# Combining the two softmax maps with the ratio of their factors, and turning with a diagonal matrix

## The diff under test

Before, VectorE multiplied the second map by -lambda / sum1 in a pass over it, and then made map0 / sum0 plus that in a second pass. After, it makes map1 x (-lambda x sum0 / sum1) + map0 in one pass, and puts 1 / sum0 on the diagonal of a 128x128 matrix; TensorE multiplies with that matrix where it had turned with the identity. The instruction changes from a transpose to a matmul. A small tile (`wlow`), used only in the first layer, gets a shorter life to make room for the diagonal matrices.

```diff
-        K["wlow"] = sb("wlow", [P, KC, RANK])
         K["B2"] = sb("B2", [P, KC, T])
         with ExitStack() as c:
 
+            K["wlow"] = sb("wlow", [P, KC, RANK], c)
...
+        diag = tile("diag", [P, 2, P])
...
                             for k in range(lo, hi):
-                                mm = nc.tensor.transpose(psW[:, (k - lo) * P:(k - lo + 1) * P], S[:, t % 2, 0, k * P:(k + 1) * P], ident[:])
+                                mm = nc.tensor.matmul(psW[:, (k - lo) * P:(k - lo + 1) * P], S[:, t % 2, 0, k * P:(k + 1) * P], diag[:, t % 2, :], start=True, stop=True)
                             mm.then_inc(s_wps, 1)
...
                         V.reciprocal(rr[:, t % 2, :], rsum[:, t % 2, :]).then_inc(s_scale, 1)
                         dve.wait_ge(s_scale, 3 * NT * i + 3 * t + 1)
-                        V.tensor_tensor(rr[:, t % 2, 1:2], rr[:, t % 2, 1:2], K["nlam"][:], ALU.mult).then_inc(s_scale, 1)
+                        V.scalar_tensor_tensor(rr[:, t % 2, 1:2], rr[:, t % 2, 1:2], rsum[:, t % 2, 0:1], K["nlam"][:], ALU.mult, ALU.mult).then_inc(s_scale, 1)
+                        V.tensor_scalar(diag[:, t % 2, :], ident[:], rr[:, t % 2, 0:1], None, ALU.mult).then_inc(s_scale, 1)
                         dve.wait_ge(s_scale, 3 * NT * i + 3 * t + 2)
-                        V.tensor_scalar(S[:, t % 2, 1, 0:n], S[:, t % 2, 1, 0:n], rr[:, t % 2, 1:2], None, ALU.mult).then_inc(s_scale, 1)
-                        dve.wait_ge(s_scale, 3 * NT * i + 3 * t + 3)
-                        V.scalar_tensor_tensor(S[:, t % 2, 0, 0:n], S[:, t % 2, 0, 0:n], rr[:, t % 2, 0:1], S[:, t % 2, 1, 0:n],
+                        V.scalar_tensor_tensor(S[:, t % 2, 0, 0:n], S[:, t % 2, 1, 0:n], rr[:, t % 2, 1:2], S[:, t % 2, 0, 0:n],
                                                ALU.mult, ALU.add).then_inc(s_wc, 1)
```

## The program it belongs to

```python
def diff_weights(s, lam):
    p = jax.nn.softmax(s, axis=-1)
    return p[:, :, 0] - lam * p[:, :, 1]
...
    def block(args):
        qi, i = args
        q_pos = i * Q_BLOCK + jnp.arange(Q_BLOCK)
        w = diff_weights(diff_scores(qi, k, q_pos, k_pos), lam)
        return jnp.einsum('bhqk,bkhe->bqhe', w, v32)
```

## Baseline

| what | us |
|---|---|
| median of three runs (lowest to highest) | 1898.99 (1894.92 to 1906.2) |
| the profiled execution: its own time | 1891.95 |
| the profiled execution: its span | 1890.3 |
| TensorE (PE) busy | 1668.3 (88%) |
| VectorE (DVE) busy | 727.8 (39%) |
| ScalarE (ACT) busy | 725.8 (38%) |

### Its profile

The page is one execution under the profiler, slowest core; times in us unless marked ns, Lnnn a source line. Parts: engine busy times, 40 slices in busy tenths (PEclk is TensorE's granted clock), DMA queues, the critical chain, the costliest instruction groups (busy, mean ns, idle before and its releaser), DMA issues. The chain is left out here.

```text
span 1890.3 us, 33046 instructions
## 1 busy us (share of the span) xinstructions
PE 1668.3 (88%) x10523; PEld 1334.3 (71%) x10523; DVE 727.8 (39%) x1323; ACT 725.8 (38%) x1308; POOL 233.0 (12%) x375
## 2 busy tenths in 40 slices
PE   4599999999999959699898988989989799898698
PEld 3378989988988859566575665756666566665598
DVE  5517637537446443413215133151231512315421
ACT  2424243243243141344345343454434443445411
POOL 0010100100100000022030220301203112030000
PEclk7699989979989879899999999999999999999799
DMA  8532241231330253323121230222302213031143
GB/s 292 187 95 63 61 135 56 85 120 46 93 112 24 70 170 91 125 81 102 31 69 56 67 89 12 84 60 62 94 8 85 63 56 101 7 88 52 35 125 91
DMA packets 129198, 157.95 MB, mean 84 GB/s; under 512 B 13442, under 2 KB 104097, under 8 KB 129130
## 3 DMA queue, kind: packets, MB, share of 16 engines
q0 software_dynamic: 23776, 73.46, 13.2%
q1 hardware_dynamic: 94410, 70.54, 12.3%
q10 hardware_dynamic: 10944, 12.98, 2.0%
HBM read 127.33 MB, written 29.59 MB: 83 GB/s over the span
## 5 line engine op out<-in xcount | busy, mean ns | idle before, releaser
L1411 PE MATMUL at_psP<-B,w 128*128 128x352 f32 x768 | 239.4, 468 | 16.1 <-ACTq L1577 16.1
L1411 PEld LDWEIGHTS at_psP<-B,w 128*128 128x128 f32 x768 | 147.0, 194 | 98.5 <-issue 23.8
L1396 POOL DMA_DIRECT2D at_vc<-in_cache_v x256 | 137.9, 539 | 275.5 <-issue 275.5
L1122 PE MATMUL op_ps<-op_G_high,op_w_high 128*128 128x352 f32 x384 | 127.3, 331 | 30.1 <-DVE op_G_low L1192 25.6
L599 PE MATMUL gl_psP<-Hh,gl_w_high 128*128 128x352 f32 x384 | 131.9, 343 | 1.8 <-ACT gl_low L785 1.4
L1420 PE MATMUL at_psP<-w,B 128*128 128x128 f32 (+1 forms) x1152 | 132.4, 275 | 0.0
L1420 PEld LDWEIGHTS at_psP<-w,B 128*128 128x128 f32 (+1 forms) x1152 | 129.6, 183 | 2.7
L599 PE MATMUL gl_psP<-Hh,gl_w_low 128*128 128x352 f32 x384 | 128.1, 334 | 0.0
L599 PE MATMUL gl_psP<-Hl,gl_w_high 128*128 128x352 f32 x384 | 128.1, 334 | 0.0
L1122 PE MATMUL op_ps<-op_G_low,op_w_high 128*128 128x352 f32 x384 | 125.3, 326 | 0.0
L1122 PE MATMUL op_ps<-op_G_high,op_w_low 128*128 128x352 f32 x384 | 125.3, 326 | 0.0
(11 more groups left out here) (264 smaller groups left out, 3147.3 us busy)
## 6 DMA issues: line engine op xcount, KB each, us to landing
at_kc<-in_cache_k SPq DMA_DIRECT2D x256, 64.0 KB, 1.9
at_vc<-in_cache_v POOLq DMA_DIRECT2D x256, 64.0 KB, 2.2
w<-in_w_in_a POOLq DMA_DIRECT2D x24, 512.0 KB, 7.2
gl_wm<-in_ada_w_b POOLq DMA_DIRECT2D x24, 512.0 KB, 4.6
gl_wm<-in_ada_w_kv POOLq DMA_DIRECT2D x16, 512.0 KB, 6.4
su_w<-in_ada_w_a POOLq DMA_DIRECT2D x6, 1024.0 KB, 10.4
su_w<-in_ada_w_a SPq DMA_DIRECT2D x6, 1024.0 KB, 14.5
scr_xT<-B ACTq DMA_DIRECT2D x1, 4224.0 KB, 19.4
```

The source lines that it names most:

```text
L1122: mm = nc.tensor.matmul(ps[:, u % 2, 0:THIRD], ws[:, b, k, :], thirds(gs[:, k, :])[j], start=(k == 0 and n == 0), stop=(k == KC - 1 and n ...
L1396: pool.dma_start(vc[:, bass.ds(n, 1), :], A["cache_v"][bass.ds(page, 1), :, bass.ds(i, 1), :].rearrange("n p h d -> p (n h) d")).then_inc( ...
L1411: mm = nc.tensor.matmul(psP[:, unit % 2, 0:THIRD], w[name][:, k, :], thirds(src[:, k, :])[unit % 3], start=(k == 0), stop=(k == KC - 1))
```

## Expected

It took the ring of VectorE, TensorE and ScalarE in the heads' tile loop as the bound, with combining and turning both on the path. 34 - 15 = 19 us on 1899 gave 1918 us; it named 1917, range 1903 to 1932.

## Timing with the edit

New time over old: 1.0069, so slower.

| | us |
|---|---|
| before, median of 11 runs (lowest to highest) | 1898.99 (1891.55 to 1906.2) |
| after, median of 11 runs (lowest to highest) | 1912.37 (1908.35 to 1915.55) |
| ratio after to before | 1.0069, 95% interval 1.0051 to 1.0086 |
| profiled execution, before and after | 1891.95 and 1913.44 |

The ratio is worth +13.1 us, between +9.7 and +16.3. The kernel got slower by 0.7%.

A forecast was written before the change was run, and what follows sets the result against it.

The forecast's parts named there:

- the added passes: TensorE's turning in the heads' tile loop: 288 more passes at 0.118 us each, about 34 us more inside the ring.
- the VectorE pass that goes: VectorE's combining in the tile loop: 64 passes of middle 0.52 us go, 0.285 us each for the diagonal comes, saving 15 us.
- counter-case: Tile loop: added TensorE passes fall into ScalarE's and VectorE's spare time, only 15 us saving counts, 1884 us; chance of faster 0.05.

## Review

### Why the prediction was right

**The main cause.** In fp32 a matmul runs as two TensorE instructions a block where the transpose runs as one: turning went from 288 instructions to 576. They lie in a ring (combine, turn, copy, exponential, combine). From the third tile of a head to the eighth it has no slack: measured between the reciprocals with which VectorE begins to combine those two tiles, the third head took 28.44 us before, 31.64 us with the transposes alone changed to matmuls, 26.14 us with the shorter combining alone, and 29.35 us with both. In the whole kernel, changing the transpose to a matmul alone made the kernel 31 us slower (23 to 38); the shorter combining alone made it 17.7 us faster (11 to 24); together 13.3 us, against the 13.1 us (9.7 to 16.3) measured for the change.

**The direction and its mechanism held.** The forecast priced the added passes at 34 us and the VectorE pass that goes at 15 us, both on the path, and summed to 19 us. That makes 1918 us, and it named 1917 us; measured were 1912.37 us. The counter-case named there, that the passes fall into spare time and only the VectorE saving counts (1884 us), needs the new turning to cost nothing on the path; turning by matmul alone cost 31 us. The time of that counter-case is nearly what the combining alone took, 1883.75 us, since it is the saving without the passes.

**The sizes were off, and on balance both terms the same way.** The added passes cost 31 us and not 34, and the shorter combining saved 17.7 us and not 15, so the forecast of 19 us came out 6 us too high. Both forecasts lie within the intervals of the two measurements (23 to 38 and 11 to 24). Inside each term larger errors partly cancelled, so that each came this close is in part luck. They lie in three places:

- The saving of the combining was put too low where it counts. The forecast took the pass that goes less the 0.285 us of building the diagonal. In tiles three to seven of a head that is 0.42 + 0.48 + 0.55 + 0.62 + 0.69 - 5 x 0.285 = 1.3 us; the run with the combining alone gained 2.3 us there. Building the diagonal takes 0.28 us, but the last pass starts 0.19 us after it starts; and a wait of one VectorE step for another went too. Over 8 heads this is about 8 us more gain than forecast.
- The passes cost somewhat more in the ring than 0.118 us: 3.20 us for the 25 blocks of tiles three to seven, 0.128 us each. With the blocks turned twice as transposes in place of the matmul, a pass cost 0.109 us there, and the rest is 0.06 us for each group of up to four blocks turned by matmul.
- Not every tile is in the ring, but the forecast counted all eight: about 4 us of its gain and 88 of its 288 passes, 10 us, lie in the first, second and last tiles. In the second tile ScalarE waits for the store of the keys in five of the eight heads, before and after. The timeline of ScalarE in the third head before:

```profile
1120.78 0.60 ACT L1651 ACTIVATE at_ko<-at_psP 128x512 f32<-128x512 f32 x1 [2.68 <-DMA out_k_s<-at_ko]
```

The same wait after:

```profile
1122.04 0.60 ACT L1652 ACTIVATE at_ko<-at_psP 128x512 f32<-128x512 f32 x1 [3.17 <-DMA out_k_s<-at_ko]
```

From the first reciprocal to the third this head took 7.94 us before and 7.97 us after: what the two tiles gained or lost went into that wait. The five heads with the wait took 7.91 to 8.14 us before and 7.95 to 8.57 after. The other three moved by +1.71, -0.56 and +0.61 us; the first of these is no mark of the change, since with the memory layout alone that head took 10.23 us, against 8.66 before and 10.37 after.

**In the last tile neither the gain nor the whole cost counts.** TensorE has other work before it turns the last tile's weights, so the combining is not waited for: the turning starts 2.75 us after the reciprocal before and after, though the last pass of the combining starts 0.66 us sooner after the change. The timeline of TensorE in the fourth head before; its eighth reciprocal was at 1270.59:

```profile
1273.34 0.60 PE L1457 MATMUL at_psW<-ident,at_S 128*128 128x128 f32 x4
1273.87 1.44 PE L1481 MATMUL at_psP<-at_ko,at_QZ 128*32 128x512 f32 x4
1275.25 0.66 PE L1457 MATMUL at_psW<-ident,at_S 128*128 128x128 f32 x4
1275.74 1.65 PE L1411 MATMUL at_psP<-B,w 128*128 128x352 f32 x5
```

The same in the second head after, with its eighth reciprocal at 1032.15; in neither stretch had the clock fallen:

```profile
1034.90 1.06 PE L1458 MATMUL at_psW<-at_diag,at_S 128*128 128x128 f32 x8
1035.88 1.05 PE L1482 MATMUL at_psP<-at_ko,at_QZ 128*32 128x512 f32 x4
1036.87 1.16 PE L1458 MATMUL at_psW<-at_diag,at_S 128*128 128x128 f32 x8
1037.86 1.35 PE L1412 MATMUL at_psP<-B,w 128*128 128x352 f32 x4
```

From the reciprocal to the next projection went 5.15 us before and 5.71 us after, 0.56 us more. The eight passes add 0.46 + 0.50 us, and 0.39 us comes back, because the scores of the cached keys between them took 1.05 us and not 1.44.

**The account.** From the third reciprocal to the eighth a typical head went from 28.43 to 29.35 us. These 0.92 us and the 0.56 us behind the last reciprocal make 1.48 us a head, 11.8 us for 8 heads. Measured were 13.1 us (9.7 to 16.3); what is left is within the interval, and whether it is more falls of the clock, the first two tiles or chance was not settled.

The Trainium skill, page "FP8 and Floating Point Precision", section "TensorE Precision Notes", says that true FP32 takes four passes through the array. The profile counts two instructions a matmul and one a transpose; it shows the factor of two that decided here, and no row shows four.

### What to carry to other kernels

Before work is folded from VectorE into a matmul that already runs as a transpose, count its instructions in the profile: in fp32 a transpose of a 128x128 block stood as one and a matmul with the same shapes as two, so a "free" multiplication that took matmuls in place of transposes cost 31 us on 288 blocks. Ask next which of the two engines is waited for in the ring; here both were, so the cheaper step on one side had to be weighed against the dearer on the other, tile by tile. And ask whether the factor is needed at all: it is one number for each query and head, and by the reference the norm over the head that follows divides it out but for its small constant. With the factor left out of the output, the transposes kept and the diagonal still built, the kernel took 1883.75 us.

### What the runs showed of the hardware that was not expected

**A VectorE pass can cost less of the path than its length.** After the change the 128x128 pass that builds the diagonal takes 0.28 us, from 1139.55 to 1139.83 in one tile, and the next pass, which waits for the small product before it and not for the diagonal, starts at 1139.74. The Trainium skill, page "VectorE: DVE Perf Modes", section "The DRAIN you can't avoid", says that a next operation that is not held starts before the one ahead has emptied its pipeline; this trace agrees, with 0.09 us of overlap.

**The granted clock moves between executions, and it is worth microseconds.** The 11 executions after the change ran at a mean granted clock of 0.922 to 0.932; the one at 0.922 took 1915.55 us, the one at 0.932 took 1909.77 us. In the fourth head TensorE sat idle for 2.65 us in the eighth tile, before and after the change. The windows view before (from and to in us, length, busy times and counts of PE, PEld, DVE, ACT, POOL, granted clock, DMA share, GB/s), for the stretch behind that idle time and one behind the 2.16 us of idle time at the head's end:

```profile
1270.60:1274.00 3.40, 3.13 (x27) 3.00 (x28) 2.36 (x4) 0.99 (x3) 0.00 (x0) 1.00 0.00 0
1299.00:1304.00 5.00, 4.58 (x10) 2.83 (x11) 0.00 (x0) 2.53 (x3) 1.64 (x3) 0.66 0.55 172
```

The same two places after:

```profile
1276.70:1281.00 4.30, 4.00 (x22) 4.03 (x23) 1.78 (x4) 0.64 (x2) 0.00 (x0) 0.60 0.00 0
1307.00:1312.00 5.00, 4.26 (x9) 2.67 (x10) 0.00 (x0) 2.38 (x3) 1.64 (x3) 0.66 0.61 171
```

And the value product in the first of these windows, from the timeline of TensorE after:

```profile
1277.00 3.29 PE L1466 MATMUL at_psO<-at_wT,at_v 128*128 128x128 f32 x14 [2.65 <-ACT G L1644]
```

After the change the engine ran part of that stretch at 1.2 GHz (a mean of 0.60 of full speed), and the same 14 instructions took 3.29 us; at 1.00, in the kernel before, they took 1.80 us. Behind the same idle time the clock fell in some heads and not in others, in both kernels: from the third head to the seventh the profiled execution before fell at one of the two places in each head, and the one after at both. From the last reciprocal to the next projection a fall at the first place cost 1.2 us in four heads and 1.6 us in one before, and 1.6 us in all five after. That is a part of why the profiled executions are 21.5 us apart and the medians 13.4; the profiled execution before also lies 7 us below its median.

Whether the change makes such falls more frequent is open. Counted at these two places in the first seven heads, in one profiled execution each, the clock fell 8 times before, 9 with the memory layout alone and 8 with the shorter combining alone, but 10 with the transposes alone changed to matmuls, 11 with each block transposed twice and 12 after the change. The mean granted clock of all executions does not show it: 0.922 to 0.932 after, and 0.921 to 0.932 in the 19 of the kernel before.
